# First stage of a decoder layer: three early columns instead of two, ScalarE normalising, root a tile ahead, fewer idle products

## The diff under test

`EARLY` is 3: three columns are computed during normalisation, in pieces of 6 of their 24 k-steps after each transposed tile; the third column uses the chunk buffers `ps_raw` and `ps_pair`. x has four buffers instead of two. ScalarE now normalises (scale and bias), with the bias, minus mean times root, made by a one-column VectorE operation. GpSimd makes the root of tile t+1 ahead of its multiplication of tile t. The loops over tiles are unrolled. Chunk splitting in this stage starts after the last early product and covers 25 chunks; 15 instead of 12 chunks are split in the second stage, the additional ones at the end of three of its four groups. The idle products at the end of the first stage go from 52 to 8. Bookkeeping lines of the diff are left out here.

```diff
-FIRST_QK = 2 * (GATES - 2) + 1
+FIRST_QK = 2 * (GATES - 3)
+MORE_CHUNKS = 3
...
-    EARLY = 2
+    EARLY = 3
     GT = NT // P
+    XB = 4
+    PIECE = EARLY * KT // GT
...
+        xt = sb("np_x", [P, XB, D])
...
+                for i in range(2):
+                    load_x(i, i)
                 sp.dma_start(g_row[:], ln_g.partition_broadcast(P)).then_inc(rows_loaded, 16)
                 sp.dma_start(b_row[:], ln_b.partition_broadcast(P)).then_inc(rows_loaded, 16)
+                for i in range(2, XB):
+                    load_x(i, i)
+                sp.dma_start(bias[:], router_bias.partition_broadcast(P)).then_inc(bias_loaded, 16)
                 for b in range(2):
                     load_weights(sp, w_tiles, w_raw, w_loaded, b, b)
                     sp.sem_inc(h_stored[b], 16)
+                sp.dma_start(ps.raw[:], w_tiles[2]).then_inc(third_loaded, 16)
...
+                for q in range(TT):
+                    for i in range(GT):
+                        if q < TT - 1:
+                            sp.wait_ge(scaled, GT * q + i + 1)
+                            load_x(GT * q + i + XB, i)
+                        store_h(q, i)
+                        if q == 2 and i in (1, 2):
+                            sp.wait_ge(w_split, 3 - i if i == 2 else 2)
+                            if i == 2:
+                                sp.sem_inc(w_loaded[0], 16)
+                            load_weights(sp, w_tiles, w_raw, w_loaded, 2 + i, i % 2)
+                        if q > 1 and i < EARLY:
+                            early(q - 2, i)
+                for m in range(EARLY):
+                    early(TT - 2, m)
...
+                def root(t):
                     pool.wait_ge(stat_chain, 4 * t + 4)
-                    nc.gpsimd.tensor_tensor(mv[:, b, 3:4], mv[:, b, 2:3], half[:], ALU.pow).then_inc(rstd_done, 1)
-                    pool.wait_ge(h_stored[b], 16 * (GT // 2 * q + i // 2) + 16)
+                    nc.gpsimd.tensor_tensor(mv[:, t % 2, 3:4], mv[:, t % 2, 2:3], half[:], ALU.pow
+                                            ).then_inc(rstd_done, 1)
+                def scale(t):
+                    pool.wait_ge(h_stored[t % 2], 16 * (t // 2) + 16)
                     pool.wait_ge(turned, t + 1)
                     pool.wait_ge(rows_loaded, 32)
                     pool.wait_ge(normed, t + 1)
-                    nc.gpsimd.tensor_tensor(hn[:, b], xt[:, b], g_row[:], ALU.mult).then_inc(scaled, 1)
+                    nc.gpsimd.tensor_tensor(hn[:, t % 2], xt[:, t % XB], g_row[:], ALU.mult).then_inc(scaled, 1)
+                root(0)
+                for t in range(TILES):
+                    if t + 1 < TILES:
+                        root(t + 1)
+                    scale(t)
+                pool.wait_ge(third_loaded, 16)
+                pool.dma_start(ps.dst[0, :, 0], ps.raw[:]).then_inc(ps.stored, 16)
+                pool.wait_ge(ps.stored, 16)
+                pool.wait_ge(product_done, EARLY * TT)
                 load_chunk(pool, ps, 0)
-                groups(pool, tile, lambda q, m: None)
-                pool.wait_ge(ps.loaded, 16)
-                pool.dma_start(ps.dst[0, :, 0], ps.raw[:]).then_inc(ps.stored, 16)
-                with pool.Fori(EARLY // 2, GATES // 2) as j:
+                for n in range(2):
+                    low_chunk(pool, ps, n, n + 1)
+                with pool.Fori(2, GATES // 2 - 1) as j:
                     for i in range(4):
-                        n = 4 * (j - EARLY // 2) + i
+                        n = 4 * j - 6 + i
                         low_chunk(pool, ps, n, n + 1)
+                for n in range(FIRST_QK - 4, FIRST_QK - 1):
+                    low_chunk(pool, ps, n, n + 1)
...
+                def normalise(t):
+                    act.wait_ge(shifts_done, t + 1)
+                    nc.scalar.activation(xt[:, t % XB], xt[:, t % XB], ACT.Identity, bias=mv[:, t % 2, 4:5],
+                                         scale=mv[:, t % 2, 3:4]).then_inc(normed, 1)
...
+                normalise(0)
                 high_w(0, 1)
+                for t in range(TILES):
+                    if t + 1 < TILES:
+                        normalise(t + 1)
+                    if t == 0:
+                        high_w(1, 1)
+                    if t == 1:
+                        act.wait_ge(third_loaded, 16)
+                        nc.scalar.copy(ps.pair[:, 0], ps.raw[:]).then_inc(w_high, 1)
+                    if t > 0:
+                        high_part(t - 1)
+                    q, i = t // GT, t % GT
+                    if q > 1 and i < EARLY:
+                        early(q - 2, i)
+                high_part(TILES - 1)
+                for m in range(EARLY):
+                    early(TT - 2, m)
                 early(TT - 1, 0)
                 early(TT - 1, 1)
+                high_w(1, 2)
+                early(TT - 1, 2)
+                def column(m, b, count, chunks=2):
+                    high_w(1 - b, count)
+                    for t in range(TT):
+                        evacuate(t, TT * m + t + 1, uses(m, t))
+                        if t % 2 == 0 and t // 2 < chunks:
+                            high_chunk(act, ps, 2 * m - 6 + t // 2)
+                column(3, 1, 3)
+                with act.Fori(2, GATES // 2 - 1) as j:
                     for b in range(2):
+                        column(2 * j + b, b, j + 1 + b)
+                column(GATES - 2, 0, GATES // 2)
+                column(GATES - 1, 1, GATES // 2 + 1, 1)
...
+                    if t > 1:
+                        dve.wait_ge(normed, t - 1)
...
+                def mean_shift(t):
                     dve.wait_ge(rstd_done, t + 1)
-                    nc.vector.tensor_scalar(xt[:, b], xt[:, b], mv[:, b, 0:1], mv[:, b, 3:4],
-                                            ALU.subtract, ALU.mult).then_inc(normed, 1)
-                    if isinstance(t, int) and t < EARLY:
-                        low_w(b, t)
-                    else:
-                        low_part(t - 2, b)
+                    nc.vector.tensor_scalar(mv[:, t % 2, 4:5], mv[:, t % 2, 0:1], mv[:, t % 2, 3:4], -1.0,
+                                            ALU.mult, ALU.mult).then_inc(shifts_done, 1)
                 dve.sem_inc(lo_done, 2)
-                groups(dve, tile, lambda q, m: None)
-                shift(TILES - 1, 1)
-                low_part(TILES - 2, 0)
-                low_part(TILES - 1, 1)
-                low_w(0, EARLY)
-                with dve.Fori(EARLY // 2, GATES // 2) as j:
+                statistics(0)
+                mean_shift(0)
+                for t in range(TILES):
+                    if t + 1 < TILES:
+                        statistics(t + 1)
+                    if t > 0:
+                        shift(t - 1)
+                    if t + 1 < TILES:
+                        mean_shift(t + 1)
+                    if t in (5, 6):
+                        low_w(t - 5, t - 5)
+                    if t == 7:
+                        dve.wait_ge(w_high, 3)
+                        nc.vector.tensor_tensor(ps.pair[:, 1], ps.raw[:], f32(ps.pair[:, 0]), ALU.subtract
+                                                ).then_inc(w_split, 1)
+                    if t > 1:
+                        low_part(t - 2)
+                shift(TILES - 1)
+                low_part(TILES - 2)
+                low_part(TILES - 1)
+                low_w(1, EARLY)
+                low_w(0, EARLY + 1)
...
-                def early_half(q, m, half):
-                    if half == 0:
-                        pe.wait_ge(lo_done, GT * q + GT + 2)
-                        pe.wait_ge(evacuated, EARLY * q + m + 1)
-                    last = product_unit(nc, acc[:, m], w_hi, w_lo, hT_hi, hT_lo, m, bass.ds(q * NT, NT),
-                                        range(KT // 2 * half, KT // 2 * (half + 1)))
-                    if half == 1:
-                        last.then_inc(product_done, 1)
+                def early(q, piece):
+                    for x in range(PIECE * piece, PIECE * (piece + 1)):
+                        m, k = x // KT, x % KT
+                        if k == 0:
+                            if m == 0:
+                                pe.wait_ge(lo_done, GT * q + GT + 2)
+                            if q == 0:
+                                pe.wait_ge(w_split, m + 1)
+                            pe.wait_ge(evacuated, EARLY * q + m + 1)
+                        hi, lo, b = (w_hi, w_lo, m) if m < 2 else (ps.pair[:, 0:1], ps.pair[:, 1:2], 0)
+                        last = product_unit(nc, acc[:, m], hi, lo, hT_hi, hT_lo, b, bass.ds(q * NT, NT), [k])
+                        if k == KT - 1:
+                            last.then_inc(product_done, 1)
+                def column(m, b):
+                    pe.wait_ge(w_split, m + 1)
+                    for t in range(TT):
+                        pe.wait_ge(evacuated, TT * m + t + 1 - TT + EARLY)
```

(93 more changed lines are left out.)

29 lines of the change are left out of this document (5 added, 24 removed).

## The program it belongs to

```
h = layer_norm(x, ln_in_g, ln_in_b)             # x: 2048 x 1024 float32
proj = h @ w_in                                 # w_in: 1024 x 5120, as 40 columns of 128
# columns 0-15: inputs of the three token mixers (q, k in columns 6-9)
# columns 16-39: gate logits
gates = sigmoid(proj[gate columns] + b_gate)
merged = sum of gates[i] * (branch[i] @ w_br[i])
h = layer_norm(ALPHA * h + merged @ w_o, ...)   # then grouped experts and a last layer norm
```

## Baseline

| | us |
|---|---|
| median of 3 executions | 2030.35 (2026.53 to 2031.27) |
| profiled execution, its own time | 2029.07 |
| its span | 2027.5 |
| TensorE matmul busy | 1882.1 (93% of the span) |
| VectorE busy | 819.1 (40%) |
| GpSimd busy | 558.1 (28%) |
| ScalarE busy | 498.4 (25%) |
| median time from issue to landing, store of `np_out` (256 KB, x64) | 2.5 |
| median time from issue to landing, load of `ps_raw` (512 KB, x32) | 6.0 |

### Profiler output for the unedited kernel

One profiled execution on the slowest core, in us unless ns is written; L12 is line 12 of the kernel. 1 busy time (PEld: TensorE's weight loads), 2 busy tenths in 40 slices (PEclk: granted clock), 3 DMA queues, 4 the chain that ended last, 5 costly groups with the idle time before them and its releaser, 6 DMA issues. The chain is left out here.

```text
span 2027.5 us, 25008 instructions
## 1 busy us (share of the span) xinstructions
PE 1882.1 (93%) x8668; PEld 1506.5 (74%) x8669; DVE 819.1 (40%) x1244; ACT 498.4 (25%) x751; POOL 558.1 (28%) x510
## 2 busy tenths in 40 slices
PE   3799999999999989999999987999999689999996
PEld 2678888878787777877888875887888566676673
DVE  6711111113322316665666556886333323333332
ACT  1222222222331324444444432002111010110110
POOL 5613233223322311020111100003444203344343
PEclk9899999999999999999999998999999789999998
DMA  6545665664755652333433108973222482433410
GB/s 220 205 153 202 228 219 203 229 213 164 241 190 184 225 169 69 115 104 88 129 91 107 45 31 265 248 214 136 71 75 83 161 316 86 175 129 131 186 50 21
DMA packets 113312, 312.74 MB, mean 154 GB/s; under 512 B 11729, under 2 KB 23633, under 8 KB 103505
## 3 DMA queue, kind: packets, MB, share of 16 engines
q1 hardware_dynamic: 95328, 227.80, 33.8%
q0 software_dynamic: 17904, 83.90, 12.3%
HBM read 191.06 MB, written 129.50 MB: 158 GB/s over the span
## 5 line engine op out<-in xcount | busy, mean ns | idle before, releaser
L60 DVE TENSOR_TENSOR w_lo<-w_raw,w_hi 128x1024 fp32r<-128x1024 f32 x40 | 66.5, 1662 | 432.7 <-ACT w_hi L54 394.0
L68 PE MATMUL np_acc<-hT_hi,w_hi 128*128 128x512 f32 (+1 forms) x512 | 203.3, 397 | 4.4 <-DVE hT_lo L335 3.4
L1100 DVE TENSOR_TENSOR_SCAN at_s<-at_s 128x512 f32<-128x512 f32 (+3 forms) x160 | 175.1, 1095 | 70.4 <-POOL at_s L911 40.5
L70 PE MATMUL np_acc<-hT_hi,w_lo 128*128 128x512 f32 (+1 forms) x512 | 201.7, 394 | 0.0
L69 PE MATMUL np_acc<-hT_lo,w_hi 128*128 128x512 f32 (+1 forms) x512 | 201.6, 394 | 0.0
L68 PE MATMUL gm_acc<-hT_hi,w_hi 128*128 128x512 f32 x384 | 154.7, 403 | 3.8 <-ACTq L619 3.8
L68 PE MATMUL at_acc<-hT_hi,w_hi 128*128 128x512 f32 x384 | 152.4, 397 | 5.9 <-PEq L497 5.9
L70 PE MATMUL at_acc<-hT_hi,w_lo 128*128 128x512 f32 x384 | 151.7, 395 | 0.0
L69 PE MATMUL at_acc<-hT_lo,w_hi 128*128 128x512 f32 x384 | 151.7, 395 | 0.0
L69 PE MATMUL gm_acc<-hT_lo,w_hi 128*128 128x512 f32 x384 | 151.6, 395 | 0.0
L70 PE MATMUL gm_acc<-hT_hi,w_lo 128*128 128x512 f32 x384 | 151.2, 394 | 0.0
(11 more groups left out here) (230 smaller groups left out, 3665.4 us busy)
## 6 DMA issues: line engine op xcount, KB each, us to landing
ex_split_scratch<-ps_pair POOLq DMA_DIRECT2D x32, 1024.0 KB, 5.4
gu_w<-ex_split_scratch SPq DMA_DIRECT2D x32, 1024.0 KB, 9.2
mb_gate<-projT_scratch SPq DMA_DIRECT2D x32, 768.0 KB, 7.6
w_raw<-w_in_in SPq DMA_DIRECT2D x40, 512.0 KB, 4.6
ps_raw<-gu_w_in POOLq DMA_DIRECT2D x32, 512.0 KB, 6.0
projT_scratch<-np_out SPq DMA_DIRECT2D x64, 256.0 KB, 2.5
projT_scratch<-gm_out SPq DMA_DIRECT2D x48, 256.0 KB, 2.7
projT_scratch<-at_out SPq DMA_DIRECT2D x48, 256.0 KB, 2.5
```

The costliest lines, as they stand in the source:

```text
L60: nc.vector.tensor_tensor(w_lo[:, b], w_raw[:, b], f32(w_hi[:, b]), ALU.subtract).then_inc(w_split, 1)
L68: nc.tensor.matmul(out, w_hi[:, b, w], hT_hi[:, k, x], start=k == 0, stop=False)
L70: last = nc.tensor.matmul(out, w_lo[:, b, w], hT_hi[:, k, x], start=False, stop=k == KT - 1)
L1100: nc.vector.tensor_tensor_scan(x, x, x, start, ALU.mult, ALU.min).then_inc(scanned, 1)
```

## Measured

The kernel now needs 1.1% less time.

The changed kernel takes 2005.88 us (median of 4 executions, 2004.84 to 2011.62) against 2029.96 before (now also the median of 4): a ratio of 0.989, 95% interval 0.9867 to 0.9912, so faster by 24 us, a little over one per cent. The profiled execution has a span of 2004.3 us against 2027.5, so 23.2 us less. The two traces place them as follows.

A forecast was written before the change was run, and what follows sets the result against it. VectorE was taken to set the pace during normalisation and TensorE after it. The sum was 20 us in the first stage plus 8 at the boundary minus 1 in the second: 27 us less, so 2003.5 us, range 1995 to 2013.

The forecast's parts named there:

- 20 us in the first stage: First stage: last product at 404 us, from 349 us of products, 12 for eleven turns and 4 of leftover holes; 20 less.
- The pace of a tile: Normalisation on VectorE: the 0.81 us operation leaves for a tiny one, so a tile takes about 4.6 us instead of 5.3.
- TensorE becomes the limit at 5.1 us per tile: Normalisation: three columns make 72 products per four tiles, 16.3 us, plus four turns of 1.07; TensorE's holes close.
- First product at 39 us: Start of first stage: products begin at about 39 us instead of 42.3, the weights' later low parts partly paying back gains.
- Clock: First stage: products priced at 0.227 us each throughout, with no term for a stretch at the lower clock level.
- the way to slower: Added splits delay second-stage groups by about 8 us each, first stage at half clock some 30 us: about 2037 us; chance 0.03.
- Boundary, 8 us: End of first stage: 44 idle products (10 us) go; last product to next stage about 7.5 us instead of 15.8.
- its three terms: Boundary after the last product: last copy 0.6 us, store 2.5 us and handover 3.8 us.
- Second stage, 1 us lost: Second stage: three chunks moved there cost perhaps 1 us, as TensorE is full and the splits precede the next group.

## Looking back

### Why the prediction was right, and which of its steps were wrong

The prediction was 2003.5 us, range 1995 to 2013; measured were 2005.88, from 2029.96. It summed 20 us in the first stage, 8 at the boundary and 1 lost in the second stage; the traces have 14.2, 10.5 and 1.5 lost. So the first stage gave 5.8 us less and the boundary 2.5 more than the sum said, and that the total came within 4 us of the predicted gain is in part luck.

**Main cause.** The gain has two parts. The larger, 14.2 us, comes from keeping TensorE full while the tiles are normalised. From its first product to the end of the stage's last one TensorE was idle 14.0 us before and 4.2 after, and busy 367.4 and 359.8 us on the same products: its mean granted clock was 0.79 over 32 us between 58 and 98 us before, and 1.00 there after. That is 9.8 us of closed holes and 7.6 of clock, less 3.2 us by which the first product came later. With the third early column taken away again, the rest of the change kept, the last product of the stage started at 419.0 us instead of 409.3 and the kernel took 2018.5 us. So 9.7 of the 14.2 us hang on the third column; the rest of the change, with two columns, gives the other 4.5 (from 423.5).

The second part, 10.5 us at the boundary, comes from the background splitting of expert weights. The next stage (its first GpSimd operation) starts 8.1 to 8.4 us after GpSimd's last transfer, the load of the next chunk, was issued, in each of these kernels:

| kernel | last real product ends | GpSimd's last issue | next stage starts | behind the issue |
|---|---|---|---|---|
| before | 423.7 | 431.08 | 439.27 | 8.2 |
| before, 8 idle products | 423.3 | 430.64 | 438.83 | 8.2 |
| before, 8 idle products, chunks taken up earlier | 424.4 | 434.50 | 442.64 | 8.1 |
| changed | 409.5 | 406.16 | 414.58 | 8.4 |
| changed, normalising on VectorE | 436.1 | 433.95 | 442.27 | 8.3 |
| changed, two early columns | 419.2 | 418.12 | 426.43 | 8.3 |
| changed, low parts of the weights moved | 404.0 | 402.06 | 410.38 | 8.3 |

From the last real product, and so from its copy and store, the distance is anything between 5.1 and 18.2 us, so these do not set the start. The change splits 25 instead of 28 chunks in the first stage, and the last issue moved from 7.4 us behind the last product to 3.3 us ahead of it, 10.7 us, which is the shortening of the boundary. No run moved the chunks by themselves. Cutting the idle products from 52 to 8 in the kernel before gained nothing (2030.46 us). It matters only in company: with 52 of them put back the changed kernel took 2012.19 us, 6.3 more, as the stage then ended with them.

**The pace of a tile, predicted 4.6 us.** Right for the plain tiles, 4.69; the three tiles that also held a low part of weights took 7.9 to 8.3. But I gave the pace to the move of the operation alone. Moved to ScalarE in the kernel before, without the root ahead, it left the time as it was (2030.8 us): GpSimd's multiplication waited 1.7 to 2.4 us for the normalisation instead of 1.02. With the root ahead but the operation on VectorE, the changed kernel took 2034.1 us: VectorE's 0.81 us became 2.85 beside GpSimd's multiplication, and a tile 7.3 us. In these two runs neither part gained without the other; the root ahead alone in the kernel before was not run.

**TensorE becomes the limit at 5.1 us per tile.** Right from 62 us on (5.0 us from one group of transposes to the next), not before.

**First product at 39 us.** This step failed; it came at 45.5, later than before, and it is why 20 us became 14.2, since from the first product to the end of the last one the sum had 365 us and 364.0 were measured. The prediction let the low parts of the weights pay back part of an earlier start, without a price. In their place they overlapped GpSimd's multiplication of 2.35 us and took 3.24 to 3.28 us. Moved by one operation, they took 1.22, the first product started at 43.2, the last one 5.5 us earlier, and the kernel took 2000.9 us. I also overlooked that ScalarE would wait 7 us for weights ahead of tile 1's normalisation; putting this right alone gained 2.2 us at the first product and nothing measurable in the kernel. Neither brought the first product to 39 us, and the two together were not run.

**Clock.** The sum builds the stage up from products at full rate (0.227 us each), so it took for granted that no stretch at the lower level would be left, and never said so. In the kernel before that level was visible in the page's slices, and its going gave 7.6 of the measured us. That it went was right, but the prediction gave no reason for it and held the lower level possible only as the way to slower.

**Boundary, 8 us.** The size was near, the mechanism wrong. The prediction took the idle products for what the next stage waited for, because they ended 3.8 us before it, and then put the last copy, the last store and the same 3.8 us in their place: about 7.5 us (its three terms add up to 6.9), where 5.3 were measured. GpSimd's load, issued at 431.08 and landing 5.5 us later, was nearer still. Why the end of a stage waits for GpSimd's transfers isn't in the code as a wait for them, and it stays open which event it is: the next stage comes 8.1 to 8.4 us behind the load's issue and 2.4 to 2.7 us behind its landing, both equally steady, the 1024 KB store issued 0.6 us ahead of it moves along, and neither was taken away by itself.

**Second stage, 1 us lost.** The number was near, 1.5, but not for the reason given. TensorE was busy 2.1 us less there, 285.0 against 287.1: before, its first 8 us ran at a mean granted clock of 0.66, after at 1.00. It was idle 3.6 us more. 2.5 of these are one wait for GpSimd's preparation of `gm_vT`, 12 us into the stage and ahead of the splitting of its first chunk, so no added chunk caused it: TensorE got there after 11.2 us instead of 13.5, and GpSimd's operation, behind the stage's first loads, started 1.2 us later. What is left, 0.9 us more of waiting for VectorE's `gm_vn`, is all that the added chunks can be seen to cost.

### What to carry to other kernels

Before pricing an operation that is moved, to another engine or to another place in the order, look at what will run beside it there: two kinds of VectorE operation on SBUF took 2 us longer here when GpSimd's multiplication had started first, and one of them, put ahead of it, made GpSimd's 0.65 us longer instead, which cost less (2000.9 us against 2005.9). A gap at the end of a stage belongs to whatever ends last in a way that moves with it; measure the distance from each candidate, the background transfers of GpSimd among them, in more than one kernel, before giving it to the idle products. Filling the holes of TensorE paid twice here, 9.8 us as idle time and 7.6 as clock, and the windows of the kernel before showed the lower level behind the holes.

### What the runs showed of the hardware

- VectorE and GpSimd excluded each other in these operations on SBUF. A subtraction with both inputs in SBUF took 3.24 us beside GpSimd's multiplication and 1.22 away from it; a subtract-and-multiply with one SBUF input took 2.85 us beside it and 0.81 away from it. Statistics and the low part that reads PSUM kept their 1.28 and 1.21 us beside the same multiplication. The Trainium skill, page "SBUF — State Buffer", section "Who interferes with whom", says that the two share a port pair as an exclusive lock, that a VectorE instruction with two SBUF inputs contends with a GpSimd one that reads SBUF, and that `tensor_scalar` can enter a mode that takes the pair; these traces agree, in both cases.
- Whoever started second took longer. GpSimd's multiplication took 3.0 instead of 2.35 us when VectorE's low part had begun ahead of it, and its one-column root 1.48 instead of 0.55 us beside VectorE's addition of the shift, which kept its 1.23 us.
- It shows as a longer operation, not as a wait: the row with 3.24 us has no idle time before it.
- The next stage followed GpSimd's last transfer 8.1 to 8.4 us behind its issue, 5.5 to 6.0 us of which until it had landed, in seven kernels, also where the last other engine had ended 12 us earlier. Only where the idle products ended later still (52 of them in the changed kernel) did the stage end with them, 14.0 us behind the issue.
- ScalarE's normalisation of 128x1024 took 1.24 us against VectorE's 0.81, and was still the faster choice in the changed kernel (2005.9 us against 2034.1): it kept its 1.24 us beside GpSimd's multiplication, where VectorE's took 2.85.
